# Keeping the last eight activation blocks of a dense expert layer in SBUF between two stages

### Which function is being tuned?

```
def peer(xn, wq, subkeys, u, v):        # cut
    ...                                 # 8 heads x 16 experts chosen per token: idx, g
    def block(args):
        xb, ib, gb = args
        a = jnp.einsum('td,tkd->tk', xb, u[ib]).astype(jnp.float32)
        act = (jax.nn.gelu(a, approximate=False) * gb).astype(xb.dtype)
        return jnp.einsum('tk,tkd->td', act, v[ib])
```

### Which lines change?

The gelu of the last eight up blocks (keys 120 to 127) goes straight into the two buffers `af` from which the down stage reads, with no store and no load. The down stage takes these keys first, then keys 0 to 119; v and gates are loaded in that order. The four activation loads ahead of the loop are gone, and the gates loads follow directly on the first two v loads. `weigh` waits for the gelu itself in the first eight blocks.

```diff
+KEPT = 2 * GRP
...
-                sp.dma_start(vf[h // 2 % 2][:, k:k + 2], v_blocks[:, 2 * h:2 * h + 2, :]).then_inc(v_ready[h % 4], 16)
+                key = (2 * h - KEPT) % NK
+                sp.dma_start(vf[h // 2 % 2][:, k:k + 2], v_blocks[:, key:key + 2, :]).then_inc(v_ready[h % 4], 16)
...
             def load_a(h):
-                if h >= 4:
-                    sp.wait_ge(act_done, 2 * (h - 3))
-                k = 2 * (h % 2)
-                sp.dma_start(af[h // 2 % 2][:, k:k + 2], scr_a[2 * h:2 * h + 2].rearrange("k p n -> p k n")).then_inc(a_ready[h % 4], 16)
+                sp.wait_ge(act_done, 2 * (h - 3))
+                k, key = 2 * (h % 2), 2 * h - KEPT
+                sp.dma_start(af[h // 2 % 2][:, k:k + 2], scr_a[key:key + 2].rearrange("k p n -> p k n")).then_inc(a_ready[h % 4], 16)
...
+                key = (GRP * g - KEPT) % NK
...
             load_v(0)
             load_v(1)
-            sp.wait_ge(best_ready, NT)
-            for i in range(2):
-                sp.wait_ge(ga_out[i], 16 * GRP)
-            for h in range(4):
-                load_a(h)
             for i in range(2):
                 sp.wait_ge(g_out[i], 16 * PARTS // 2)
             sp.wait_ge(g_mm, UNITS)
...
-                sp.wait_ge(ga_out[i], 16 * NK // 2)
+                sp.wait_ge(ga_out[i], 16 * (NK - KEPT) // 2)
...
             def gelu(n):
-                if n >= 2:
+                kept = n - (NK - KEPT)
+                if kept == 0:
+                    act.wait_ge(best_ready, NT)
+                if kept < 0 and n >= 2:
                     act.wait_ge(ga_out[n % 2], 16 * (n // 2))
                 act.wait_ge(up_done, n + 1)
-                a.activation(gst_a[:, n % 2], ps[:, n % 2, :], ACT.Gelu).then_inc(gelu_done, 1)
-                act.wait_ge(gelu_done, n + 1)
-                act.dma_start(scr_a[n], gst_a[:, n % 2]).then_inc(ga_out[n % 2], 16)
+                into = gst_a[:, n % 2] if kept < 0 else af[kept // GRP][:, kept % GRP]
+                a.activation(into, ps[:, n % 2, :], ACT.Gelu).then_inc(gelu_done, 1)
+                if kept < 0:
+                    act.wait_ge(gelu_done, n + 1)
+                    act.dma_start(scr_a[n], gst_a[:, n % 2]).then_inc(ga_out[n % 2], 16)
...
-                if n % 2 == 0:
-                    dve.wait_ge(a_ready[n // 2 % 4], 16 * (n // 8 + 1))
+                if n < KEPT:
+                    dve.wait_ge(gelu_done, NK - KEPT + n + 1)
+                elif n % 2 == 0:
+                    dve.wait_ge(a_ready[n // 2 % 4], 16 * (n // 8))
```

More of the change, by code:

```diff
@@ L583, in load_gates @@
                     sp.wait_ge(weighed, GRP * (g - 1))
-                sp.dma_start(gf[g % 2], scr_g[:, :, g * GRP:(g + 1) * GRP].rearrange("s p k n -> p s (k n)")).then_inc(gates_in[g % 2], 16)
+                key = (GRP * g - KEPT) % NK
+                sp.dma_start(gf[g % 2], scr_g[:, :, key:key + GRP].rearrange("s p k n -> p s (k n)")).then_inc(gates_in[g % 2], 16)
             sp.wait_ge(Q["A"]["ps_copied"], 2 * PH)
```

### Where does the old version spend its time?

How to read it: one execution, slowest core, us unless ns; L and a number is a source line. 1 busy time by engine, 2 the same in 40 slices (tenths; PEclk the granted TensorE clock), 3 DMA queues, 4 the chain that set the end, 5 groups by cost and what they waited for, 6 DMA issues and landing times.

```text
span 2404.6 us, 27192 instructions
## 1 busy us (share of the span) xinstructions
PE 2251.4 (94%) x9856; PEld 1125.4 (47%) x9992; DVE 1794.6 (75%) x3557; ACT 789.8 (33%) x1223; POOL 772.4 (32%) x617
## 2 busy tenths in 40 slices
PE   7979999988889889999999999869999999999897
PEld 5446644445445434445445455424444444444443
DVE  3350088778746698999999988678988898888373
ACT  4241113116121224454444444323333233232203
POOL 0000101110627402323233345435455544544150
PEclk9989999999899999999999999979999999999998
DMA  5423413223769746887878799999999999999261
GB/s 175 140 77 134 149 70 114 79 70 123 243 213 388 278 138 232 306 297 273 325 281 308 257 371 353 383 390 387 389 389 389 386 387 387 387 389 358 101 224 65
DMA packets 244053, 625.41 MB, mean 260 GB/s; under 512 B 18640, under 2 KB 84560, under 8 KB 232656
## 3 DMA queue, kind: packets, MB, share of 16 engines
q1 hardware_dynamic: 146544, 275.49, 32.6%
q0 software_dynamic: 75776, 274.76, 31.1%
q10 hardware_dynamic: 21600, 73.41, 7.7%
HBM read 547.05 MB, written 76.55 MB: 259 GB/s over the span
## 4 chain that ended last, share of the span: by engine, by line
PE 58%; DVE 30%; DMA 6%; issue 2%; ACT 2%; SPq 1%; POOL 1%; DVEq 0%; ACTq 0%; POOLq 0%
PE ps L1033 28%; PE ps L740 21%; DVE arena L1698 6%; DVE arena L1597 5%; DVE arena L1778 3%; PE ps L844 3%; DMA arena<-peer_u,pk 2%; DVE pk L1621 2%; DVE pk L1618 2%; DVE arena L1774 1%; DVE arena L1775 1%; DMA arena<-peer_v,pk 1%; PE ps L988 1%; DVE pk L1620 1%; DVE arena L1619 1%
## 5 line engine op out<-in xcount | busy, mean ns | idle before, releaser
L988 PE MATMUL ps<-arena 128*128 128x512 bf16 x2998 | 670.3, 381 | 28.4 <-DVE arena L1597 18.0
L1033 PE MATMUL ps<-arena 128*128 128x512 bf16 x3010 | 662.3, 380 | 22.9 <-DVE arena L1804 19.5
L677 POOL DMA_INDIRECT arena<-peer_u,pk x256 | 361.1, 1411 | 641.8 <-DVE pk L1698 576.1
L740 PE MATMUL ps<-arena 128*128 128x512 f32 (+2 forms) x1552 | 555.2, 515 | 9.5 <-DMA arena<-peer_wq 3.4
L677 POOL DMA_INDIRECT arena<-peer_v,pk x256 | 364.0, 1422 | 423.1 <-DVE arena L1713 393.1
L1033 PEld LDWEIGHTS ps<-arena 128*128 128x128 bf16 x3072 | 301.2, 98 | 384.0 <-issue 23.2
L988 PEld LDWEIGHTS ps<-arena 128*128 128x128 bf16 x3072 | 298.1, 98 | 378.9 <-DVE arena L1597 23.7
L740 PEld LDWEIGHTS ps<-arena 128*128 128x128 f32 x1552 | 286.5, 194 | 257.7 <-issue 241.2
L1698 DVE CUSTOM_DVE_ANT_0 arena<-arena 128x1024 f32<-128x1024 f32 x256 | 308.8, 1220 | 109.6 <-DMA arena<-peer_u,pk 107.9
L1713 DVE SCALAR_TENSOR_TENSOR arena<-arena,pk 128x1024 f32<-128x1024 f32 x256 | 328.2, 1282 | 82.0 <-DMA arena<-peer_v,pk 75.0
L1354 ACT ACTIVATE arena<-arena 128x1024 bf16<-128x1024 f32 x128 | 134.6, 1054 | 447.5 <-PE ps L1033 257.3
(11 more groups left out here) (180 smaller groups left out, 1602.2 us busy)
## 6 DMA issues: line engine op xcount, KB each, us to landing
arena<-uT SPq DMA_DIRECT2D x128, 512.0 KB, 5.2
arena<-peer_v SPq DMA_DIRECT2D x64, 1024.0 KB, 15.5
scr_gelu<-arena ACTq DMA_DIRECT2D x128, 256.0 KB, 5.3
scr_gates<-arena ACTq DMA_DIRECT2D x16, 2048.0 KB, 11.2
arena<-scr_gelu SPq DMA_DIRECT2D x64, 512.0 KB, 11.4
arena<-scr_gates SPq DMA_DIRECT2D x32, 1024.0 KB, 14.6
arena<-w_in SPq DMA_DIRECT2D x14, 2048.0 KB, 8.0
arena<-peer_wq SPq DMA_DIRECT2D x8, 2048.0 KB, 9.2
```

What stands on the lines that cost most here:

```text
L677: g.indirect_dma_start(out=u_rows[place], out_offset=None, in_=peer_u if r < NS * NSLOT else peer_v, in_offset=bass.IndirectOffsetOnAxis(a ...
L740: mm = nc.tensor.matmul(out, lhs(c), rhs(c), start=(c == 0), stop=(c == n - 1))
L988: mm = nc.tensor.matmul(ps[:, n % 2, :], w[n % 4][:, c, :], x[:, c, :], start=(c == 0 and w is uh and x is xh), stop=(c == DC - 1 and w is ...
L1033: mm = nc.tensor.matmul(ps[:, 2 * t + half, :], abf[b][:, pa, k, t * P:(t + 1) * P], vbf[b][:, pv, k, half * 512:half * 512 + 512], start= ...
```

### How long did it take before?

| | |
|---|---|
| median of 3 runs (range) | 2404.47 us (2402.38 to 2408.89) |
| the profiled execution: its time, its span | 2406.43 us, 2404.6 us |
| granted TensorE clock, mean | 0.974 |
| TensorE matmul busy | 2251.4 us, 94% |
| up matmuls, L988 | 670.3 us busy, 28.4 us idle before |
| down matmuls, L1033 | 662.3 us busy, 22.9 us idle before |
| last gelu of the up stage starts | 1580.37 us |
| first and last down matmul start | 1599.7 us, 2265.1 us |
| HBM read, written | 547.05 MB, 76.55 MB |

### What did the forecast say?

DMA traffic was taken to bound the wait before the down stage: 10.8 us by bytes, 10 or 11 by VectorE, discounted for gathers to 9.5 us off, 2395.0 us, range 2387.0 to 2400.5 us.

### Did it help?

The edit hardly moved the run time (-0.19%).

The kernel with the change takes 2402.49 us (median of 20 runs, 2398.42 to 2409.82), the kernel before 2407.56 us (20 runs, 2401.52 to 2413.82): a ratio of 0.9981, 95% interval 0.9974 to 0.9987, or about 4.6 us less (the medians alone differ by 5.1 us). It is faster, by about half of what was forecast.

A forecast was written before the change was run, and what follows sets the result against it.

The forecast's parts named there:

- the gap between the stages sets the end: Between last up and first down block TensorE waits 19.47 us; bringing the first down block forward brings the end forward.
- The way to the slower side: Down stage starts earlier into full DMA queues, v blocks come late, TensorE stalls and its clock falls: 2412 us; slower 0.06.
- the removed loads bring the v load forward: DMA chain through the gap: four 512 KB activation loads ahead of the gates go, relieving gates and v loads (19.20 us).
- the second path: VectorE before the first down product: first splits of v at 1586.63 us, then some 7 us; unless earlier, gain near 6.
- half of the burst gone: VectorE waited 8.13 us for one gathered row during the burst; halving it should free 4 to 5 us, giving 10 or 11.
- 4.2 MB at 390 GB/s is 10.8 us: Stretch before the down stage: four activation loads and eight 256 KB stores gone, 4.2 MB at about 390 GB/s, 10.8 us.

### Why was the prediction wrong?

The cause first: the change removed what had ended last before the first down matmul, a v load behind the gates loads, but VectorE's eight gathered v rows of the last up blocks stood close behind and were not brought forward. With the change the gap between the last gelu and the first down matmul fell from 19.4 to 15.9 us only; with these eight rows put off into the down stage as well it is 8.8 us, and the kernel takes 2394.22 us instead of 2402.49.

- That the gap between the stages sets the end, and that the down stage follows it unchanged: right. First to last down matmul took 665.4 us before and 665.5 after. The way to the slower side, a down stage starved by full queues, did not come.
- That the removed loads bring the v load forward: right. Before, the cast that needs it waited until 1597.30 us, 16.9 us after the last gelu began; after, the load landed 0.5 us after that gelu began, and the cast ran without a wait as the fifth of a stretch from 1583.72 to 1588.55 us. The gates loads took 5.17 us to issue instead of 21.46. The order alone, with the activation loads moved behind the gates loads and all bytes kept, gave nothing (2409.05 us against 2407.55).
- That VectorE is the second path, and would stop the gain near 6 us if it came no sooner: right, and this path ruled. From its first split of v to the first down matmul it took 7.2 us, where some 7 were forecast (with three weighings, not two). But VectorE came later, not merely no sooner: its first split of v began 6.3 us after the last gelu before, 8.7 us after it with the change, and so the gap shrank by 3.5 us and not by 6.
- **The failed step: that half of the burst gone would free 4 to 5 us of VectorE's wait for gathered rows, and carry the gain beyond 6 us to 10 or 11.** It freed about 1 us for the u rows and lost more for the v rows. The dot products waited 15.1 us for u rows around the seam before and 14.0 after, and the u gathers took 12.3 us to land before and 11.4 after (median of eight); over the last eight v rows VectorE waited 6.6 us before and 9.8 after. Why the v rows waited longer stays open: with the load of the last layer's gate weights moved out of that stretch they still waited 9.5 us, and so they did, 9.6 us, with the order alone changed.
- Why the u rows gained so little is argued from the queues and not tried. The removed loads stood behind two v loads in the queue of SyncE. While the last gates store was landing (14.16 us before, 14.9 after), that queue moved 2.23 MB before and 2.57 MB after, so gathers and store had it beside them throughout. The Trainium skill ("DMA: Bandwidth & Descriptors", section "Queues, rings and completion order") says that a DMA engine takes turns between the queues that have work for it, packet by packet. The trace agrees in so far as none of the three queues at work was kept out: their shares of the engines' time were 36.0, 35.7 and 29.7% before, and 28.8, 44.1 and 24.2% after (stores, loads of SyncE, gathers). By that rule a queue that is made shorter, but not empty, gives the others nothing. A queue that ran empty did give: in the kernel before with the eight rows put off, GpSimd issued no gather for 21.11 us, and the queue of SyncE moved 1.49 MB in 5.5 us, where it had moved 0.44 MB beside gathers.
- The sum "4.2 MB at 390 GB/s is 10.8 us", for the four loads and eight stores that are gone, treated bytes as one pool. The bytes did not all stand ahead of the same thing: against the last gelu the v load gained 16.4 us, the rows about nothing. Nor was the rate kept: it was 401 and 399 GB/s in the two stretches up to 1578 us before, 361 and 360 after.
- Of the 7.5 us between the 2395.0 us forecast and the 2402.49 measured, 3.1 us are chance: the forecast counted from the median of three runs, 2404.47 us, where twenty runs gave 2407.56. The other 4.4 us are the gain that did not come.

The windows of the two kernels show these rates (stretch: its length, busy time of PE, PEld, DVE, ACT and POOL, then granted clock, DMA share and GB/s). Before:

```profile
1541.00:1557.00 16.00, 14.69 (x68) 6.43 (x67) 5.89 (x9) 5.70 (x7) 6.12 (x5) 1.00 1.01 401
1557.00:1578.00 21.00, 16.10 (x62) 6.79 (x64) 13.59 (x17) 2.10 (x4) 9.06 (x8) 0.84 1.04 399
```

After:

```profile
1545.00:1562.00 17.00, 15.22 (x71) 6.71 (x69) 5.43 (x9) 6.45 (x8) 4.80 (x5) 1.00 0.97 361
1562.00:1578.00 16.00, 13.31 (x49) 5.50 (x50) 11.48 (x16) 0.91 (x2) 7.77 (x6) 0.79 1.09 360
```

What stays open: with the eight rows put off in both, the kernels with and without the change have gaps of 8.8 and 9.9 us, 1.1 us apart, while their medians, 2394.22 and 2400.68 us, are 6.5 us apart. In the two profiled executions (2388.02 and 2398.86 us) the rest lies outside the gap. The down stage took 666.4 and 667.7 us, with more waits for products in the kernel without the change. The larger shares are in parts that the change leaves alone: the up stage began at 813.3 and 816.8 us, and from the last down matmul to the end it took 138.5 and 143.0 us. Six and twelve runs don't tell whether this is scatter. How the gain divides between the loads and the stores that are gone was not tried.

### What carries over to other kernels?

When a transfer that ends last is removed, look up in the trace when the next engine in line was ready, and count on the gain up to there; anything beyond needs its own proof. Ask of bytes taken out of one DMA queue what stood behind them: here that was the v load of the same queue, which gained, while the gathers of another queue gained almost nothing as long as the shortened queue still had work. Background work that waits for gathers should not stand in an engine's program right ahead of a seam: by the medians, putting eight rows behind it was worth 6.9 us here in the kernel before and 8.3 us with the change, and keeping eight blocks on chip 5.1 us.

### What did the runs show of the hardware?

- Gathers of single rows held back the plain loads beside them. With eight rows put off in the kernel before, so that no gather was issued for 21.11 us, the same 1 MB v load landed in 10.27 us instead of 19.20 us, though all other loads stayed. Part of this is the rest of the gates load ahead of it in the queue: in 5.5 us that queue moved 1.49 MB in 2926 packets without gathers (101.1% of the engines' time), and 0.44 MB in 873 packets beside them (31.3%, the gathers 64.0%).
- The DMA share was as high with fewer bytes: 1.09 at 360 GB/s from 1562 to 1578 us after, 1.04 at 399 GB/s from 1557 to 1578 us before. The first of these held more small packets: the queue of SyncE, with the gates loads in runs of 512 bytes, moved 2.10 MB in 4035 packets there, against 3.12 MB in 2386 before.

From the DMA views of these stretches, before and then after (queue, kind: packets, MB, share of the 16 engines):

```profile
q1 hardware_dynamic: 2386, 3.12, 41.1%
```

```profile
q1 hardware_dynamic: 4035, 2.10, 49.7%
```
